# The four slices of an adaLN projection, moved through four column groups of the TensorE array

**Profiler page.** How to read it: one execution, slowest core, us unless ns; L and a number is a source line. 1 busy time by engine, 2 the same in 40 slices (tenths; PEclk the granted TensorE clock), 3 DMA queues, 4 the chain that set the end, 5 groups by cost and what they waited for, 6 DMA issues and landing times.

```text
span 3185.0 us, 38394 instructions
## 1 busy us (share of the span) xinstructions
PE 3020.8 (95%) x14387; PEld 2422.2 (76%) x14387; DVE 1368.4 (43%) x2174; ACT 951.5 (30%) x1571; POOL 1016.9 (32%) x801
## 2 busy tenths in 40 slices
PE   6999989999998999999988999989978999999998
PEld 3788768888876877788767888857766888888886
DVE  5344430111011024544387999971374242333325
ACT  3344532222222244322255222163333111111113
POOL 2544322323321345211212333302445232322323
PEclk9999999999999999999999999999988999999999
DMA  5211021111122123111111111102221111111111
GB/s 194 55 37 37 11 83 53 48 51 40 46 66 74 50 79 103 44 27 27 41 34 32 50 49 49 46 1 87 63 67 34 53 46 47 45 52 46 48 51 73
DMA packets 261458, 170.53 MB, mean 54 GB/s; under 512 B 23604, under 2 KB 249452, under 8 KB 260205
## 3 DMA queue, kind: packets, MB, share of 16 engines
q1 hardware_dynamic: 259997, 163.93, 17.2%
q10 hardware_dynamic: 1360, 5.24, 0.4%
HBM read 160.69 MB, written 8.45 MB: 53 GB/s over the span
## 4 chain that ended last, share of the span: by engine, by line
PE 82%; issue 7%; DVE 6%; POOL 2%; ACT 2%; DMA 1%; SPq 0%; POOLq 0%; DVEq 0%; ACTq 0%
PE ps L322 64%; PE ps L3560 2%; PE ps L3559 2%; PE ps L3561 2%; PE ps L2404 2%; DVE score L2985 1%; PE ps L971 1%; PE ps L985 1%; POOL w_lo L306 1%; PE ps L543 1%; DVE ssq L1909 1%; DVE h_lo L1899 1%; PE ps L1490 1%; PE ps L1493 1%; DMA rows<-in_norm_ffn_post 0%
## 5 line engine op out<-in xcount | busy, mean ns | idle before, releaser
L322 PE MATMUL ps<-h_hi,w_hi 128*128 128x512 f32 x2864 | 1143.8, 399 | 53.5 <-POOL w_lo L306 23.4
L322 PE MATMUL ps<-h_lo,w_hi 128*128 128x512 f32 x2864 | 1126.1, 393 | 0.0
L322 PE MATMUL ps<-h_hi,w_lo 128*128 128x512 f32 x2864 | 1125.3, 393 | 0.0
L306 POOL TENSOR_TENSOR w_lo<-raw,w_hi 128x512 fp32r<-128x512 f32 (+2 forms) x556 | 660.0, 1209 | 1367.8 <-ACT w_hi L299 1367.5
L322 PEld LDWEIGHTS ps<-h_hi,w_hi 128*128 128x128 f32 x2864 | 544.7, 190 | 178.0 <-issue 40.8
L322 PEld LDWEIGHTS ps<-h_hi,w_lo 128*128 128x128 f32 x2864 | 543.7, 190 | 116.4
L322 PEld LDWEIGHTS ps<-h_lo,w_hi 128*128 128x128 f32 x2864 | 544.9, 190 | 113.5 <-issue 3.1
L299 ACT ACTIVATE w_hi<-raw 128x512 fp32r<-128x512 f32 (+2 forms) x556 | 288.2, 567 | 894.2 <-PE ps L322 684.4
L3509 DVE TENSOR_TENSOR act<-gate,ps 128x1024 f32<-128x1024 f32 x22 | 26.9, 1221 | 446.1 <-PE ps L322 446.1
L3518 DVE TENSOR_TENSOR acc<-acc,ps 128x1024 f32<-128x1024 f32 x160 | 195.4, 1221 | 28.6 <-PE ps L3561 28.6
L1194 DVE TENSOR_TENSOR part<-sig,ps 128x1024 f32<-128x1024 f32 x40 | 48.6, 1216 | 356.9 <-PE ps L322 276.1
(11 more groups left out here) (423 smaller groups left out, 3572.8 us busy)
## 6 DMA issues: line engine op xcount, KB each, us to landing
raw<-in_w_in SPq DMA_DIRECT2D x88, 512.0 KB, 4.0
raw<-in_w_ffn_gate_up SPq DMA_DIRECT2D x44, 512.0 KB, 3.8
raw<-in_w_out SPq DMA_DIRECT2D x32, 512.0 KB, 3.7
raw<-in_w_gate SPq DMA_DIRECT2D x32, 512.0 KB, 3.6
raw<-in_w_ffn_down SPq DMA_DIRECT2D x22, 512.0 KB, 3.5
w_ada<-in_w_ada SPq DMA_DIRECT2D x8, 1024.0 KB, 8.2
x_tok<-in_x ACTq DMA_DIRECT2D x4, 1024.0 KB, 14.1
residual_gate<-in_w_ada SPq DMA_DIRECT2D x8, 512.0 KB
```

The source lines that it names most:

```text
L306: pool.tensor_tensor(w_lo[:, s, cut], raw[:, s, cut], w_hi[:, s, cut].bitcast(F32), ALU.subtract).then_inc(split.sem, 1)
L322: last = pe.matmul(dst, w[:, chunk[0] % 2, k], x(k), start=(k == ks[0] and n == 0), stop=(k == ks[-1] and n == 2))
```

**Old kernel.**

- median of 3 runs: 3184.91 us (3179.95 to 3188.21)
- the profiled execution, its span: 3186.75 us, 3185.0 us
- PE (TensorE matmul) busy: 3020.8 us, 95% of the span
- VectorE, GpSimd, ScalarE busy: 1368.4, 1016.9, 951.5 us
- mean granted TensorE clock: 0.976
- matmuls of `contract` (line 543): 64 records, 31.2 us busy

**Computes.**

```python
mod_l = silu(c) @ w_ada + b_ada            # c: (1, 1024), w_ada: (1024, 3072)
mod_c = silu(c_ctx) @ w_ada + b_ada
sh_l, sc_l, gt_l = split(mod_l[:, None, :], 3, axis=-1)
sh_c, sc_c, gt_c = split(mod_c, 3, axis=-1)
h_lat = rmsnorm(x, norm_g) * (1.0 + sc_l) + sh_l      # x: 1024 tokens
h_ctx = rmsnorm(ctx, norm_g) * (1.0 + sc_c) + sh_c    # ctx: 256 tokens
pl = split_proj(h_lat @ w_in + b_in)                  # and so on: attention, convolution, FFT, ...
```

**Change tried.** The four slices of a block are written to two rows each of one bank, at partitions 0, 32, 64 and 96, and so stand in four groups of 32 columns of the array; before, all four were written to partitions 0 and 1 of four banks. The two copies into `mod_rows`, of 1024 columns each, become four of 512.

```diff
+                def pair_of(n):
+
+                    return slice(32 * n, 32 * n + 2)
...
                     act.wait_ge(aux2.sem, aux2.at(KT))
-                    act.activation(mod_rows[:, 0:D], ps[2][0:2, :], ACT.Copy).then_inc(evicted.sem, 1)
+                    for n in range(2):
+                        last = act.activation(mod_rows[:, n * HALF:n * HALF + HALF], ps[2][pair_of(n), 0:HALF], ACT.Copy)
+                    last.then_inc(evicted.sem, 1)
...
                     dve.wait_ge(aux2.sem, aux2.at(KT))
-                    dve.tensor_copy(mod_rows[:, D:2 * D], ps[3][0:2, :]).then_inc(evicted2.sem, 1)
+                    for n in range(2, 4):
+                        last = dve.tensor_copy(mod_rows[:, n * HALF:n * HALF + HALF], ps[2][pair_of(n), 0:HALF])
+                    last.then_inc(evicted2.sem, 1)
...
                         for n in range(4):
-                            last = pe.matmul(ps[2 + n // 2][0:2, n % 2 * HALF:n % 2 * HALF + HALF], cond[:, k],
+                            last = pe.matmul(ps[2][pair_of(n), 0:HALF], cond[:, k],
                                              w_ada[:, k % SLOTS, n * HALF:n * HALF + HALF], start=(k == 0), stop=(k == KT - 1))
                         last.then_inc(aux2.sem, 1)
```

**Forecast.** TensorE's contractions were taken to bound the setup from 24 us, their gain handed on to the end. Savings of 0.9 + 3.2 + 1.5 + 3.1 = 8.7 us, less 0.2 for copies, gave 8.5 us; forecast 3176.0 us, range 3170.0 to 3184.0.

**Outcome.** About level: a run takes 0.38% less time than it did.

The kernel took 3172.01 us (median of 5, 3169.18 to 3175.17) against 3184.91 us before: ratio 0.9962, 95% interval 0.9952 to 0.9973, which is 12.1 us less (8.6 to 15.3).

The account below looks back on a forecast made before the run.

Parts of the forecast that it names:

- two passes at a time: Contraction blocks from 24 us: about two passes overlap even with four groups, about 2 us a block, 8.5 us gained.
- the stretch from 24 us on is paced by TensorE, and what it gives is handed on: Setup to 52.9 us: TensorE sets the pace, 3.5 us a block; an unbroken chain passes the gain to the end.
- overlap between groups can be priced from another line: Line 985, alternating array halves: 62 ns a pass against the contraction's 110 ns per 128 columns, so overlap about 1.75.
- The case named for a slower kernel: Contraction: nothing overlaps, passes into another group drain the array first, about 0.1 us each switch; time becomes 3188 us.
- about two at a time with four groups too, because the two passes of one slice follow each other in the same group: Contraction: only a slice's second pass shares time with the next slice's first; about 2 us for a block.
- 3.1 were put down: End of the contractions: blocks 6 and 7, the last two, save 3.1 us.
- 5.6 were put down: Blocks before the last two, from 26.2 us: block 2 leaves 0.9 us, blocks 3 and 4 3.2, block 5 1.5.
- just keep ahead: Setup: VectorE's normalising of the context, done at 36.6 us, and its copies stay just ahead of TensorE.
- the 0.2 us that was put down: Copies after the contractions: four in place of two, 1.22 us before, cost about 0.2 us.
- all four groups at once: Contraction: if all four groups ran together, the last two blocks would end near 42 us, gaining 11 us.
- The wrong case: Contraction: the expected case of about two passes at a time, 8.5 us or 0.27% gained.

**Why the prediction was right in direction and range, and where a step failed.**

The prediction was 3176.0 us, 8.9 us less than before; 3172.01 us was measured, 12.1 us less by the ratio (8.6 to 15.3). That the forecast lies inside this interval is no proof of its working: it stood on two passes at a time (its own sum gave 8.5 us), and four were measured.

**Main cause.** Passes in four column groups run four at a time. In the pair of blocks that ends the setup, 16 passes took 1.87 us of the chain instead of 6.97 us, and the copies of the modulation rows started at 41.39 us instead of 52.96 us: 11.57 us, all of which was handed on (11.35 us at the last step before the first long product, 47 us later). That the groups do it and not the single bank is shown by a kernel with four groups in four banks: the same 1.04 us a block, and 3173.74 us, ratio 0.9964.

**Held: the stretch from 24 us on is paced by TensorE, and what it gives is handed on.** Before, the chain from 24.08 to 52.94 us held only TensorE; behind it stand single steps in a row.

**Held: overlap between groups can be priced from another line.** The attention's passes, which alternate between two halves of the array, took 62 ns each (20 of 128 columns in 1.24 us) against 110 ns for as many columns in the contraction, where all passes stood in one group; from that a factor of 1.75 was read. With the four slices in two groups, two blocks took 3.60 us instead of 7.03: a factor of 1.95. The case named for a slower kernel, 0.1 us of draining at each switch between groups, appears in no run.

**Failed: "about two at a time with four groups too, because the two passes of one slice follow each other in the same group".** The premise was that passes start in program order, so that the second pass of a slice, waiting for its group, holds up the next slice. The runs showed otherwise. With two groups filled one behind the other, four passes of the first group stand ahead of the second group's in the program, yet two passes, one in each group, ran from the first 0.08 us of the block, and two blocks took 3.61 us, as when the groups alternate (3.60 us). The Trainium skill (TensorE: Matmul & The Clock Gate, "Step-by-step: what each phase is for") says that matmuls "stay in program order" and only weight loads are pulled ahead; here passes of another group pass by those that wait, and the measurement decides. The Trainium skill (TensorEngine Tiling (Array Packing), "Key Properties") says that different tiles can run their loads and matmuls in parallel, and its "Theoretical Speedup" gives up to 4 for a small dimension of at most 32, here the two stationary columns; the trace agrees, with 1.04 us for what took 3.59 us, drain included, and 1.90 us for what took 7.03 us, a factor of 3.7.

**Mis-sized in consequence.** The last two blocks gave 5.1 us (6.97 less 1.87) where 3.1 were put down. What lay ahead of them, the start of the context's turn, moved from 44.00 to 37.36 us, 6.6 us where 5.6 were put down. Of that 0.78 us is the earlier coming of the parameter rows, most likely chance, as they came at 23.89 to 24.04 us in the other runs; with four groups in four banks and the rows at 23.90 us, that start moved by 6.0 us, to 37.97 us. More could not come there, since VectorE, said to "just keep ahead", no longer does: its copies and normalising form most of the chain until 37.2 us. The four copies in place of two took 1.40 us for 1.22, the 0.2 us that was put down.

**The sum for each case came close, in part by luck.** For all four groups at once the prediction named an end near 42 us and a gain of 11 us; the trace shows 41.36 us, and copies 11.57 us earlier, with the 0.78 us of the rows in it. With four groups in four banks the copies came 10.16 us earlier. For two at a time it named 8.5 us; with two groups alternating the copies started 8.25 us earlier than before (44.71 us), and the kernel took 3176.75 us, 8.3 us less by the ratio (5.1 to 11.1). There errors cancel: two blocks took 3.60 us and not about 4, but the first turn of the stretch took 3.36 us instead of 1.91, at a granted clock of 0.50 to 0.60 for which nothing had been put down, and the last block waited 0.36 us for its load. The wrong case was held the likelier. The total times alone don't part two groups from four, as their intervals overlap; the rows of the setup do.

**What to carry to other kernels.**

Here the contraction's passes, with 2 stationary columns, took 0.11 us for 128 moving columns, and those of a turn of tokens, with 128 stationary columns, 0.12 us (16 in 1.90 us): filling little of the array saved next to nothing. Independent slices of such a matmul belong in different column groups, in one bank or several (both tried with four groups) and in either order (tried with two); here eight passes fell from 3.59 to 1.04 us. What the faster engine gives is read from the stretch's next bounds: here VectorE, which had kept just ahead, took over the chain, and with the four groups in four banks the last block waited 0.62 us for its reloaded slot, so some 20 us less in the eight blocks' own rows (2.55 us each) gave 11 to 12 us. Price both cases of a disputed step by the whole chain, and then test the step by itself: the total times could not part the two cases, the rows of a block could.

**What the runs showed that was not expected.**

TensorE, now with less to do, lost its clock. Before, it worked through nearly all of the wait for the parameter rows (0.75 us idle); after, it is idle from 17.5 to 23.3 us. The same stretches before and after (columns: length; PE, PEld, DVE, ACT, POOL busy and instructions; granted clock; DMA share, GB/s):

```profile
17.00:24.00 7.00, 6.33 (x26) 2.33 (x24) 2.69 (x3) 4.44 (x8) 0.00 (x0) 1.00 1.03 399
24.00:31.00 7.00, 6.92 (x38) 3.83 (x39) 4.79 (x9) 3.95 (x8) 1.39 (x2) 1.00 0.69 267
```

```profile
17.00:24.00 7.00, 1.22 (x12) 0.70 (x4) 2.57 (x3) 2.30 (x4) 0.00 (x0) 0.68 1.02 396
24.00:31.00 7.00, 6.64 (x48) 4.77 (x51) 5.32 (x10) 4.28 (x7) 1.39 (x2) 0.83 0.89 338
```

The granted clock, 1.00 before, is 0.68 and 0.83 on average over these stretches, so part of each was spent at 1.2 GHz (from 24 to 26 us it was 0.50), and the turn of the second pair of tokens took 3.18 us for 1.91. With the change alone VectorE's chain covers it; with four groups in four banks the turn stood on the chain, with 3.41 us, and so did block 2, with 1.44 us. Second, blocks of `w_ada` are asked for earlier and come between the tokens: from 17 to 24 us, at a DMA share of 1.02, the last pair of tokens landed later, and was squared from 24.12 us instead of 21.83. That the earlier requests are the reason is likely, but no run separates it. It cost nothing here: the squares were done at 26.46 us, and VectorE takes them up at 29.13 us. With four groups in four banks they were done at 29.49 us, 0.24 us before VectorE took them up.
